# A hybrid attention and convolution layer: own and halo columns of x apart, squares of x on GpSimd, 64-column values, more warming products

### Which function is being tuned?

```python
def reference(x, ...):                        # one layer, cut
    u = rms_norm(h, norm_mix_g)
    proj = einsum('bsd,de->bse', u, w_in)     # 2304 columns: gate_b, gate_c, hc, q, k, v
    y_conv = gate_b * causal_dwconv(gate_c * hc, conv_w)        # 3 taps
    q, k = rms_norm(q, q_norm_g), rms_norm(k, k_norm_g)         # per head of 64
    y_attn = sliding_window_attention(q, k, v, sinks, bias, d)  # window 128, 8 heads, 2 KV heads
    y = concat([rms_norm(y_conv), rms_norm(y_attn)])
    h = h + einsum('bse,ed->bsd', y, w_out)
    up = causal_dwconv(einsum('bsd,df->bsf', rms_norm(h), w_up), ffn_conv_w) + ffn_conv_b
    g, val = up[..., :D_FF], up[..., D_FF:]                     # D_FF = 2816
    return h + einsum('bsf,fd->bsd', silu(g) * val, w_down)
```

### What was edited?

The columns of x are laid out in two parts: the 260 own columns of all 8 tiles first, loaded in four pieces as before, then the 126 halo columns of all tiles, loaded in one piece ahead of weight unit 2. The two parts are rounded and split separately. The key tile, which alone of the first three needs the halo, moves from first to third place, and two query tiles go first. The squares of x move from ScalarE to GpSimd; VectorE adds the 8 tiles in four instructions, and one product takes the mean where there were eight. The value products take a stationary operand of 64 columns and write half of the partitions each, in place of 128 columns of which half were zeros; the two zeroing instructions go. Five more warming products follow the bias products. `MOVED` has 83 entries where it had 28, of which one line is shown.

```diff
+HX = TX - TC
 KD = D_MODEL // P
 QT = N_HEADS // 2
 CT = CONV_WIDTH // P
 FT = D_FF // P
 
 
-T_K, T_V = 0, 3
-Q_TILES = (1, 2, 4, 5)
-HEAD_TILES = (T_K,) + Q_TILES
+T_K, T_V = 2, 3
+Q_TILES = (0, 1, 4, 5)
+HEAD_TILES = (0, 1, 2, 4, 5)
+K_HEAD = HEAD_TILES.index(T_K)
...
+WARM_AGAIN = 5
...
-EVACUATED = {T_K: 4.0, Q_TILES[0]: 4.1, Q_TILES[1]: 6, T_V: 8.5, Q_TILES[2]: 10, Q_TILES[3]: 11.8}
+EVACUATED = {Q_TILES[0]: 4.0, Q_TILES[1]: 4.1, T_K: 6, T_V: 8.5, Q_TILES[2]: 10, Q_TILES[3]: 11.8}
...
-START_LOADS = (("w", 0), ("x", 0), ("x", 1), ("w", 1), ("x", 2), ("x", 3), ("w", 2))
-START_DATA = ((0, 0), 0, 1, (0, 1), 2, 3, (1, 0), (1, 1), 4, 5, 6, 7, (2, 0), (2, 1))
+START_LOADS = (("w", 0), ("x", 0), ("x", 1), ("w", 1), ("x", 2), ("x", 3), ("halo", 0), ("w", 2))
+START_DATA = ((0, 0), 0, 1, (0, 1), 2, 3, (1, 0), (1, 1), 4, 5, 6, 7, 8, 9, 10, 11, (2, 0), 12, 13, 14, 15, (2, 1))
...
+    ("attn_stat", 0): -1.7, ("copy_attn", 0): 1.938, ("copy_attn", 4): -1.88, ("copy_halo_v", 0): 1.023,
...
-        x_in = x_gains[:, KD:].rearrange("p (k t) -> p k t", k=KD)
+        x_own = x_gains[:, KD:KD + KD * TC].rearrange("p (k t) -> p k t", k=KD)
+        x_halo = x_gains[:, KD + KD * TC:].rearrange("p (k t) -> p k t", k=KD)
...
-        v32 = over_g(1, "v32", [P, 3, 4, HEAD_DIM])
-        vh32 = over_g(1, "vh32", [P, 2, 4, HEAD_DIM])
+        v32 = over_g(1, "v32", [P, 3, 2, HEAD_DIM])
+        vh32 = over_g(1, "vh32", [P, 2, 2, HEAD_DIM])
...
+                elif kind == "x":
+                    part = slice(KD + n * X_STEP * TC if n else 0, KD + (n + 1) * X_STEP * TC)
+                    sp.dma_start(x_gains[:, part], x[:, part]).then_inc(x_loaded[n], 16)
                 else:
-                    part = slice(KD + n * X_STEP * TX if n else 0, KD + (n + 1) * X_STEP * TX)
-                    sp.dma_start(x_gains[:, part], x[:, part]).then_inc(x_loaded[n], 16)
+                    part = slice(KD + KD * TC, KD + KD * TX)
+                    sp.dma_start(x_gains[:, part], x[:, part]).then_inc(halo_loaded, 16)
...
-            pool.memset(mean_eps[:, :], EPS / P).then_inc(consts_set, 1)
-            pool.memset(v32[:, :, 1:3, :], 0.0)
-            pool.memset(vh32[:, :, 1:3, :], 0.0).then_inc(zeros_set, 1)
+            pool.memset(mean_eps[:, :], EPS / D_MODEL).then_inc(consts_set, 1)
+            for n in range(KD // X_STEP):
+                pool.wait_ge(x_loaded[n], 16)
+                tiles = slice(n * X_STEP, (n + 1) * X_STEP)
+                pool.tensor_tensor(x_square[:, tiles, HX:], x_own[:, tiles, :], x_own[:, tiles, :], ALU.mult) \
+                    .then_inc(x_squared, 1)
+            pool.wait_ge(halo_loaded, 16)
+            pool.tensor_tensor(x_square[:, :, 0:HX], x_halo, x_halo, ALU.mult).then_inc(x_squared, 1)
...
+                    if s == T_K:
+                        pe.wait_ge(halo_split, k + 1)
...
-                    for b in range(2):
+                for b in range(2):
+                    for e in range(2):
+                        rows_of = slice(e * HEAD_DIM, (e + 1) * HEAD_DIM)
                         if ATTENTION[a] is None:
-                            o, part = psum[:, STAT_BANK, 0:QT * FFN_HALO], slice(0, HALO_PART)
-                            values = vh32[part, b, 2 * e:2 * e + 2, :].rearrange("p g d -> p (g d)")
+                            o, part = psum[rows_of, STAT_BANK, 0:QT * FFN_HALO], slice(0, HALO_PART)
+                            values = vh32[part, b, e, :]
                             shares = probs_t[part, e, b * P:(b + 1) * P].rearrange("p (n q) -> p n q", n=QT) \
                                 [:, :, 0:FFN_HALO]
                         else:
-                            o = psum[:, STAT_BANK, 0:2 * P]
-                            values = v32[:, 1 - ATTENTION[a][0] + b, 2 * e:2 * e + 2, :].rearrange("p g d -> p (g d)")
+                            o = psum[rows_of, STAT_BANK, 0:2 * P]
+                            values = v32[:, 1 - ATTENTION[a][0] + b, e, :]
                             shares = probs_t[:, e, b * 2 * P:(b + 1) * 2 * P]
-                        mm = pe.matmul(o, values, shares, start=(e, b) == (0, 0), stop=(e, b) == (1, 1))
+                        mm = pe.matmul(o, values, shares, start=b == 0, stop=b == 1)
...
-                    for k in range(KD):
-                        pe.wait_ge(x_squared, k + 1)
-                        mm = pe.matmul(psum[:, STAT_BANK, 0:TX], mean_model[:, :], x_square[:, k, :],
-                                       start=k == 0, stop=k == KD - 1)
-                    mm.then_inc(stat_done, 1)
+                    pe.wait_ge(x_summed, 1)
+                    statistic(ST_MIX, mean_model[:, :], square_sum[:, :], TX)
...
+                    for _ in range(WARM_AGAIN):
+                        pe.matmul(psum[:, STAT_BANK, 0:P], mean_model[:, :], mean_model[:, :], start=True, stop=True)
...
-            def square_x(k):
-                act.activation(x_square[:, k, :], x_in[:, k, :], ACT.Square).then_inc(x_squared, 1)
-
             def x_hi(k):
+                if k >= KD:
+                    act.wait_ge(halo_loaded, 16)
+                    k -= KD
+                    act.activation(u_hi[:, k, 0:HX], x_halo[:, k, :], ACT.Copy, scale=x_gains[:, k:k + 1]) \
+                       .then_inc(halo_hi_done, 1)
+                    return
                 act.wait_ge(x_loaded[k // X_STEP], 16)
-                act.activation(u_hi[:, k, :], x_in[:, k, :], ACT.Copy, scale=x_gains[:, k:k + 1]) \
+                act.activation(u_hi[:, k, HX:], x_own[:, k, :], ACT.Copy, scale=x_gains[:, k:k + 1]) \
...
-            for k in range(KD):
-                square_x(k)
...
-                    act.activation(square_sum[:, :], psum[:, STAT_BANK, 0:TX], ACT.Copy)
...
             def split_x(k):
+                if k >= KD:
+                    k -= KD
+                    dve.wait_ge(halo_hi_done, k + 1)
+                    dve.scalar_tensor_tensor(u_lo[:, k, 0:HX], x_halo[:, k, :], x_gains[:, k:k + 1],
+                                             u_hi[:, k, 0:HX].bitcast(F32), ALU.mult, ALU.subtract) \
+                       .then_inc(halo_split, 1)
+                    return
                 dve.wait_ge(x_hi_done, k + 1)
-                dve.scalar_tensor_tensor(u_lo[:, k, :], x_in[:, k, :], x_gains[:, k:k + 1], u_hi[:, k, :].bitcast(F32),
-                                         ALU.mult, ALU.subtract).then_inc(x_split, 1)
+                dve.scalar_tensor_tensor(u_lo[:, k, HX:], x_own[:, k, :], x_gains[:, k:k + 1],
+                                         u_hi[:, k, HX:].bitcast(F32), ALU.mult, ALU.subtract).then_inc(x_split, 1)
+
+            def sum_x():
+
+                dve.wait_ge(x_squared, KD // X_STEP)
+                counted(dve.tensor_tensor(x_square[:, 0:4, HX:], x_square[:, 0:4, HX:], x_square[:, 4:8, HX:], ALU.add))
+                dve.wait_ge(x_squared, KD // X_STEP + 1)
+                counted(dve.tensor_tensor(x_square[:, 0:4, 0:HX], x_square[:, 0:4, 0:HX], x_square[:, 4:8, 0:HX],
+                                          ALU.add))
+                settle()
+                counted(dve.tensor_tensor(x_square[:, 0:2, :], x_square[:, 0:2, :], x_square[:, 2:4, :], ALU.add))
+                settle()
+                dve.tensor_tensor(square_sum[:, :], x_square[:, 0, :], x_square[:, 1, :], ALU.add) \
+                   .then_inc(x_summed, 1)
```

More of the change, by code:

```diff
@@ L110 @@
                     (("weigh", 0), ("copy_attn", 0.3), ("sum_attn", 0.6)))
-OTHER_STEPS = ((-0.5, "bias"), (3.3, "mix_stat"), (3.4, "mix_root"), (6.2, "set_sinks"), (8.8, "square_rstd"),
+OTHER_STEPS = ((-0.5, "bias"), (2.5, "sum_x"), (3.3, "mix_stat"), (3.4, "mix_root"), (6.2, "set_sinks"), (8.8, "square_rstd"),
                (9.2, "mask_edge0"), (10.9, "turn_v"), (11.0, "copy_v"), (11.01, "copy_halo_v"), (15.4, "mask_edge1"), (19.9, "halo_queries"),
@@ L123 @@
 X_STEP = 2
-START_LOADS = (("w", 0), ("x", 0), ("x", 1), ("w", 1), ("x", 2), ("x", 3), ("w", 2))
-START_DATA = ((0, 0), 0, 1, (0, 1), 2, 3, (1, 0), (1, 1), 4, 5, 6, 7, (2, 0), (2, 1))
+START_LOADS = (("w", 0), ("x", 0), ("x", 1), ("w", 1), ("x", 2), ("x", 3), ("halo", 0), ("w", 2))
+START_DATA = ((0, 0), 0, 1, (0, 1), 2, 3, (1, 0), (1, 1), 4, 5, 6, 7, 8, 9, 10, 11, (2, 0), 12, 13, 14, 15, (2, 1))
 MOVED = {
[L129 to L136, removed]
+    ("attn_stat", 0): -1.7, ("copy_attn", 0): 1.938, ("copy_attn", 4): -1.88, ("copy_halo_v", 0): 1.023,
+    ("copy_odd_probs", 2): 1.607, ("copy_odd_probs", 4): -2.177, ("copy_v", 0): -2.412, ("evacuate", 2): -1.65,
+    ("evacuate", 3): -2, ("evacuate", 4): -0.9, ("evacuate", 6): 0.455, ("evacuate", 8): 0.582,
+    ("evacuate", 10): 1.933, ("evacuate", 11): 1.6, ("evacuate", 12): 1.45, ("evacuate", 14): 0.75,
+    ("evacuate", 15): 2.633, ("evacuate", 16): 0.367, ("exponentials", 2): -3.833, ("exponentials", 3): -3.775,
+    ("first_tap", 1): 1.725, ("first_tap", 3): 0.875, ("halo_queries", 0): -6.317, ("head_root", 3): 1.05,
```

(46 more changed lines are left out.)

### Where does the old version spend its time?

The page is one execution under the profiler, slowest core; times in us unless marked ns, Lnnn a source line. Parts: engine busy times, 40 slices in busy tenths (PEclk is TensorE's granted clock), DMA queues, the critical chain, the costliest instruction groups (busy, mean ns, idle before and its releaser), DMA issues.

```text
span 309.6 us, 5974 instructions; the slowest of 8 cores (307.6 to 309.6 us)
## 1 busy us (share of the span) xinstructions
PE 301.7 (97%) x2387; PEld 293.5 (95%) x2387; DVE 234.3 (76%) x431; ACT 179.4 (58%) x320; POOL 67.9 (22%) x50
## 2 busy tenths in 40 slices
PE   7799999999998999999999999999999999999996
PEld 5779999899998999999999999999999999999996
DVE  1727778787796975899999999999999984444410
ACT  2888768736465854867667666666656643333310
POOL 2000000000000000564754655655644000000000
PEclk9599999999999999999999999999999999999999
DMA  6993942333263574275455455455555658777300
GB/s 172 303 299 89 253 151 86 119 130 137 91 188 137 172 224 151 98 243 194 155 195 205 157 188 201 160 194 191 174 179 177 169 143 294 208 207 200 124 19 17
DMA packets 16695, 52.61 MB, mean 170 GB/s; under 512 B 1779, under 2 KB 4124, under 8 KB 16668
## 3 DMA queue, kind: packets, MB, share of 16 engines
q1 hardware_dynamic: 16624, 52.18, 53.5%
q10 hardware_dynamic: 44, 0.05, 0.3%
HBM read 51.16 MB, written 1.06 MB: 169 GB/s over the span
## 4 chain that ended last, share of the span: by engine, by line
PE 92%; DVE 4%; DMA 2%; ACT 0%; issue 0%; SPq 0%; DVEq 0%
PE psum L493 28%; PE psum L495 28%; PE psum L494 28%; PE psum L622 2%; DMA x_gains<-x 2%; PE psum L680 2%; PE psum L580 1%; PE psum L601 1%; DVE w_lo L397 1%; PE psum L508 1%; DVE scratch L998 1%; DVE g_lo L1002 0%; DVE scratch L988 0%; DVE u_lo L1090 0%; PE psum L515 0%
## 5 line engine op out<-in xcount | busy, mean ns | idle before, releaser
L493 PE MATMUL psum<-u_hi,w_hi 128*128 128x258 f32 (+2 forms) x496 | 145.6, 293 | 2.3 <-DVE u_lo L956 2.2
L495 PE MATMUL psum<-u_hi,w_lo 128*128 128x258 f32 (+2 forms) x496 | 141.8, 286 | 0.0
L494 PE MATMUL psum<-u_lo,w_hi 128*128 128x258 f32 (+2 forms) x496 | 141.4, 285 | 0.0
L721 ACT ACTIVATE w_hi<-w_raw 128x1024 fp32r<-128x1024 f32 (+1 forms) x91 | 93.7, 1033 | 33.9 <-PE psum L495 33.2
L397 POOL TENSOR_TENSOR w_lo<-w_raw,w_hi 128x512 fp32r<-128x512 f32 x40 | 66.1, 1674 | 167.9 <-ACT w_hi L721 167.9
L397 DVE TENSOR_TENSOR w_lo<-w_raw,w_hi 128x1024 fp32r<-128x1024 f32 (+1 forms) x71 | 84.1, 1189 | 20.8 <-ACT w_hi L721 20.7
L493 PEld LDWEIGHTS psum<-u_hi,w_hi 128*128 128x128 f32 x496 | 94.1, 190 | 3.9 <-issue 2.7
L494 PEld LDWEIGHTS psum<-u_lo,w_hi 128*128 128x128 f32 x496 | 94.6, 191 | 0.5
L495 PEld LDWEIGHTS psum<-u_hi,w_lo 128*128 128x128 f32 x496 | 94.2, 190 | 0.0
L493 PE MATMUL psum<-g_hi,w_hi 128*128 128x256 f32 (+1 forms) x240 | 67.4, 281 | 0.0
L495 PE MATMUL psum<-g_hi,w_lo 128*128 128x256 f32 (+1 forms) x240 | 67.2, 280 | 0.0
(11 more groups left out here) (121 smaller groups left out, 206.5 us busy)
## 6 DMA issues: line engine op xcount, KB each, us to landing
w_raw<-w_main SPq DMA_DIRECT2D x70, 512.0 KB, 3.3
w_raw<-w_down SPq DMA_DIRECT2D x16, 448.0 KB, 4.1
w_raw<-w_down SPq DMA_DIRECT2D x8, 512.0 KB, 4.2
x_gains<-x SPq DMA_DIRECT2D x3, 386.0 KB, 10.3
bias<-bias_rows SPq DMA_DIRECT2D x2, 512.0 KB, 7.7
out<-h SPq DMA_DIRECT2D x8, 128.0 KB, 3.9
x_gains<-x SPq DMA_DIRECT2D x1, 390.0 KB, 6.9
fix<-fixed SPq DMA_DIRECT2D x1, 128.0 KB, 6.7
```

Source lines behind the costliest of these rows:

```text
L493: pe.matmul(o, hi, a_hi, start=first, stop=False)
L494: pe.matmul(o, hi, a_lo, start=False, stop=False)
L495: return pe.matmul(o, lo, a_hi, start=False, stop=last)
L721: act.activation(w_hi[:, u % SLOTS, 0:n], w_raw[:, u % RAW_SLOTS, 0:n], ACT.Copy).then_inc(w_hi_done, 1)
```

### What were the times without the change?

| | |
|---|---|
| time, median of 3 runs | 311.5 us (311.45 to 311.75) |
| the profiled execution, span of its slowest core | 309.6 us |
| TensorE busy | 301.7 us, 97% of the span |
| VectorE busy | 234.3 us, 76% |
| ScalarE busy | 179.4 us, 58% |
| GpSimd busy | 67.9 us, 22% |
| DMA | 52.61 MB, mean 170 GB/s |
| granted clock of TensorE, by core | 0.989 to 1.000 |
| window 5 to 10 us | TensorE busy 2.36 us, clock 0.74, DMA 275 GB/s |
| window 10 to 15 us | TensorE busy 5.00 us, clock 0.57, DMA 299 GB/s |
| window 15 to 20 us | TensorE busy 5.00 us, clock 1.00, DMA 300 GB/s |

### What happened to the run time?

Run time went down by 0.84%.

The kernel takes 309.06 us (median of 4 runs, 308.4 to 309.71) against 311.53 us before: the ratio is 0.9916, with a 95% interval of 0.9903 to 0.9928. That is 2.5 us less, where 6.7 were forecast. The profiled cores now need 304.6 to 307.7 us, before 307.6 to 309.6.

The account below looks back on a forecast made before the run. The prediction took TensorE, busy for 97% of the span, to set the time. Savings of 4.5 + 3.0 + 1.0 us less 1.8 us of waits made 6.7 us, giving 304.8 us, range 302.0 to 308.8.

Parts of the forecast that it names:

- the squares by GpSimd's own time: At the start: GpSimd needs about 8 us for the squares of x, the last ending near 18 or 19 us.
- The statistic of x, 4.5 us less on TensorE: On TensorE: eight products in two instructions each, 5.19 us, become one product of 0.65 us, saving 4.5 us.
- 1.8 us against it: At units 2 to 4: TensorE arrives about 6 us sooner and may wait 1 to 2 us; 1.8 us subtracted.
- The value products, 3.0 us: In the attention steps: four full steps save 2.7 us, the halo step perhaps 0.3 us more.
- the assumption: In the value products: products on two halves of the columns overlap as the scores on row halves do, 1.06 against 1.73 us.
- The start, 1 us sooner: In the first phase: smaller x load, narrower first passes, halo columns later at full clock and warming together save 1 us.
- The smaller load: At the start: x lands about a third smaller, so the first product can begin some 0.4 us earlier.
- The warming products: At the start: they may bring the clock up sooner, counted within the 1 us put on the start.

### Why was the prediction wrong?

The measured time is 309.1 us, 2.5 us below the kernel before; the forecast was 304.8 with a range of 302.0 to 308.8. The direction was right, the size was not, and the time lies outside the range.

**The main cause of the outcome: GpSimd's squares stop VectorE just where TensorE lives on VectorE's splits.** A split is the subtraction that makes the low part of x for one of its eight tiles, a weight half the same for 512 columns of weights; TensorE needs both before it can go on. A square is one of GpSimd's instructions that square x. With the squares left out the kernel took 306.0 us against 309.1, so they cost 3.1 us; put alone into the kernel before, in place of ScalarE's, they made it slower by 4.8 us (316.55 against 311.77). On the slowest core a split of 260 columns takes 0.48 us alone and up to 1.27 us beside a square, a weight half 0.69 us and up to 2.35. The first two weight units end at 20.3 us on the median core, against 15.6 without the squares and 17.9 before the change.

This is the step that failed: the prediction priced the squares by GpSimd's own time, about 8 us, and asked only when the last one would be done. They took 6.6 us and ended at 16 us, sooner than feared. (Its rate, 1.67 us for 512 columns, would give 10 us for the 3,088 columns, not 8; that rate was measured beside VectorE's work.) What the squares do to VectorE was left out, at the start, where TensorE waits for VectorE's results one by one.

The Trainium skill, SBUF — State Buffer, section "Who interferes with whom", has the rule: an instruction of VectorE with two inputs in SBUF and one of GpSimd that reads SBUF exclude each other for a whole instruction. The traces agree: the weight half that started at 14.17 us, beside a square that ran until 15.97, ended at 16.52, and on all eight cores each of the 29 splits that started during a square ended 0.28 to 0.29 us after it.

The profile of the kernel before had a clue too, in the subtraction that makes the low part of the gated product, g_lo (the page's line for the stage where GpSimd works, then the view of one line for the first phase, where GpSimd is idle):

```profile
L1119 DVE TENSOR_TENSOR g_lo<-scratch,g_hi 128x256 fp32r<-128x256 f32 x22 | 30.2, 1374 | 0.5 <-ACT g_hi L841 0.5
L1002 DVE TENSOR_TENSOR g_lo<-scratch,g_hi x8: 420/422/426, 89.0 to 99.5; 128x258 fp32r<-128x258 f32 x8
```

It took 1,374 ns on average beside GpSimd's work and 422 ns without it.

**The statistic of x, 4.5 us less on TensorE: right as a size, and lost in the sum.** It went from 5.19 to 0.65 us. The prediction set 1.8 us against it for waits around units 2 to 4, for weights and halo. Without the squares such a wait is there: TensorE stands 1.7 us before the third unit, whose weights land at about 16 us. In the kernel after it isn't, because TensorE comes to that unit later than the weights. From the start of the third unit (in the kernel before, of the statistic of x) to the convolution statistic, the kernel without squares is 4.5 us quicker than before, and the values alone give 2.9 us of that. So the statistic nets about 1.6 us there: 4.5 less some 1.4 for the key tile's additional columns, which now lie behind that mark (24 passes of 0.18 us in place of 0.12), and some 1.5 for the rest. What this last 1.5 us is made of was not isolated. The traces show 0.4 us more of idle time of TensorE in that stretch (1.6 us against 1.1 on the median core), and 0.6 us more on the turning products of the attention: behind two of the four full steps comes now a product on half of the rows, and behind the halo step one on half of the columns, and each starts 0.20 us after the last of them, where a projection pass starts 0.03 us after it.

**The value products, 3.0 us: right.** A step took 1.01 us in place of 1.73, the halo step 0.34 in place of 0.79, together 3.3 us less. In the kernel before with this part alone the time fell by 2.8 us. Two products on different halves of the array's columns overlap as those on different halves of the rows do, which was the assumption: the eight instructions of a step start in pairs 0.006 us apart, a pair each 0.22 us, where before one started each 0.22 us. The Trainium skill, TensorE: Matmul & The Clock Gate, section "Part 3: Packing small matmuls — row/col tiling", gives a measured 2.38 times for three tiles of 32 columns; the two tiles of 64 columns here gave 1.73 / 1.01 = 1.7 times.

**The start, 1 us sooner: the gain is there without the squares, larger than priced, and most of it is lost at the third unit.** The smaller load was to bring the first product 0.4 us sooner; it comes at 8.7 us on the median core, as before (8.6). With the squares left out the first two units end at 15.6 us, 2.3 us sooner than before. But then TensorE stands 1.7 us for the third unit's weights, so that it starts only 0.5 us sooner than what followed the second unit before. Narrower passes don't make weights land sooner. In the kernel after, the squares take all of this and 2.4 us more.

The distances between the starts of the 48 passes of the first two units give an estimate of where their time goes. On the median core it is 7.1 us for the passes at full clock, 1.3 us for those at the low clock and 0.4 us of waits in the kernel before; 5.8, 1.4 and 3.8 us in the kernel after; and 5.8, none and 1.1 us without the squares.

**The clock.** The warming products were to bring it up sooner, and in the one profiled execution of each kernel they do. A pass of 258 columns takes 0.22 us at the lower of TensorE's two levels (1.2 GHz) and 0.12 us at the upper (2.4 GHz). Of the 48 passes, the median core ran 9 or 10 at the lower level in the kernel before, 14 or 15 in the kernel after, and 27 in the kernel after without the additional warming products; without the squares six of the eight cores ran none of them there. But what the warming gives in clock, the kernel after loses in waits: without the additional warming products the estimate is 2.6 us for the low clock and 2.8 us of waits, in place of 1.4 and 3.8, and the kernel took 308.4 us, too close to 309.1 to tell apart. On core 2 the passes of the kernel after ran at full clock up to 16.4 us and at half of it from there to 19.8 us, after TensorE had been idle for about half of the time between 12 and 17 us; the same core of the kernel before has 1.00 from 10.7 us on. So the waits for VectorE can cost a second time, in passes at the lower clock. They don't always: core 0 was idle as much, and its granted clock stayed at 1.00.

**What doesn't help by itself.** With the squares on ScalarE the start is free of the contention (two units done at 17.7 us), and yet the kernel takes 309.1 us: the sum is ready at 24.5 us on the slowest core, and TensorE stands 2.1 us before the statistic. The order of steps puts that statistic two half units behind the end of the second unit, and a quicker start only runs into it.

The account, in the kernel's time: without the squares the kernel is 5.5 us quicker than before (306.0 against 311.5). Of these the values give 2.8 us, measured in the kernel before, and statistic, layout and order together the other 2.7. The squares on GpSimd take 3.1 back, which leaves 2.4 us, against 2.5 measured. The kernel before differed by 0.2 to 0.4 us between the sets of runs, so the tenths are not firm.

### What carries over to other kernels?

Before work is moved to an idle GpSimd, look at what VectorE does in the same microseconds: if its instructions read two tensors in SBUF and something waits for them, each one that starts beside a GpSimd instruction can end only after that one. An engine's share of busy time says nothing on that; a pair of the same instruction with and without the neighbour, in the profile of the kernel before, does. When the start gets quicker, look at when the next weights land: here 1.7 of 2.3 us were given back there. And when one part of a change wins and another loses, run the parts alone: here one small part gave the whole of what was measured.

### What did the runs show of the hardware?

- VectorE, beside a GpSimd multiplication that reads SBUF: a split of 260 columns 1.27 us in place of 0.48, ending 0.28 us after GpSimd's instruction (11.77 to 13.05 against 11.59 to 12.76); a subtraction of 512 columns 2.35 us in place of 0.69, ending 0.55 us after it. The distance to the end of GpSimd's instruction was the same on all eight cores; the longest split lasted 2.10 us. An instruction of VectorE that was already running when GpSimd's started was not delayed.
- GpSimd was held up in turn, by less, as VectorE's instructions are short: 520 columns took 1.05 us alone, and up to 2.04 us where a split or weight half was running when it started, ending 0.91 us after that one or later. The 1.67 us for 512 columns that the prediction started from was measured beside VectorE's work.
- Float32 products on two halves of 64 columns, 256 moving columns each: 1.01 us for eight instructions that start in pairs, against 1.73 us for eight on all 128 columns and 1.06 us for eight on halves of the rows.
- On core 1 the clock column of the windows reads 1.00 while the passes take 0.22 us in place of 0.12: that core has no record of the lower clock, and the pass time is the better witness.
